# The first 1024 tokens' x: six unconverted transfers by the hardware queue into the own tokens' place, converted by ScalarE and VectorE, in an eight-core hybrid decoder layer

## The chip, the cores and the metric

The kernel runs on the 8 cores of one Trainium2 chip, with no traffic between the cores: each core has its own inputs and outputs. The metric is the device time of the slowest core, in microseconds. Each core has TensorE (matmuls), VectorE, ScalarE, GpSimd and SyncE, which run their own instruction streams and meet at semaphores, and 16 DMA engines. A transfer is issued on a queue: SyncE's (the hardware queue, q1 in the profile) or GpSimd's (the software queue, q0). Only transfers on GpSimd's queue convert the data type on their way in this kernel.

## What is computed

One layer of a hybrid decoder, for 4 prompts of 2048 tokens and 128 samples of 8 tokens, all in f32 at the outside:

```
proj = x @ w_in                                   # 2048 -> 6672 columns
glu_a, glu_b, conv_gate, qkv, dn_gate, beta_in, decay_in, mem_q, mem_gate = split(proj)
# conv group: GLU, causal depthwise conv (31), LayerNorm, silu, gate
# deltanet group: causal conv (4) + silu on q/k/v, l2-normalised q/k, gated delta rule, gated RMSNorm
#   beta = sigmoid(beta_in);  g = -exp(a_log) * softplus(decay_in + dt_bias)
#   S_t = exp(g_t) S_{t-1} + k_t u_t^T,  u_t = beta_t (v_t - exp(g_t) S_{t-1}^T k_t),  o_t = S_t^T q_t
# memory group: cross attention into 256 memory tokens, gate
y = layer_norm(alpha * x + concat(conv, deltanet, mem) @ w_out)
```

The outputs are y for all tokens, the conv states, the delta states and the memory keys and values.

## The kernel before

**Who does what.** Two cores share a prompt. Each core computes y for 1024 prompt tokens of its own and for 128 sample tokens (8 tokens of 16 samples). The delta rule needs the state that the tokens before its own leave behind, so each core first runs the first 1024 tokens of the prompt through the k and v parts of the delta rule (on the first core of a pair these are zeros), and then its own tokens. x of the first 1024 tokens, transposed, is the tile `xP` (128 x 16 x 1027, bf16: 16 blocks of 128 model columns, three columns of history in front); x of the own tokens is `xO` (128 x 16 x 1182, bf16). Both are f32 in DRAM, as `xp` (three pieces of 345, 342 and 340 columns, each 128 x 16 x 345) and `xo` (two halves of 591 columns).

**The order of the work.** All engines walk the same two loops, written out at build time: turn `b` from -2 to 17, and in it 24 slots `j`. Every slot holds a share of three kinds of work. (1) Projections: the chunks (n, x, j) of `CHUNKS`, with n = 0 to 7 for a head of the first 1024 tokens (x = 0, 1 for k and v; j = 0, 1, 2 for the three column pieces), n = 8 to 15 for a head of the own tokens, and so on. A chunk is 16 matmuls of 128 x 345 (L715); in the first turns 4 of them stand in a slot. It writes one of two PSUM banks, so a chunk waits until the chunk before the last has been taken out: by ScalarE's scaled copy (L929, semaphore `s_tap`) and three VectorE operations of the short convolution (L1198, `s_cv`); ScalarE's silu follows (L961), and GpSimd squares the k part (L1356). (2) The decay gates (`decays`), from a thin matmul of x with `wbd` (L622): for the first tokens in slot 10, which needs all of `xP`; for the own tokens in slot 50, which needs `xO`. (3) The delta rule itself, chunk by chunk: a set-up per head (lines L748 to L845 on TensorE) and a chain of small steps (L662 to L683). Behind the loops come the cross-attention and the output projection.

**Weights.** A projection weight block is 1 MiB of f32 in DRAM, 128 x 2048 (`w_blk`), and sits converted in one of four slots (`wsl`). The order per slot is `RING`: slot 0 takes ("P",0,0), then ("P",2,0); slot 1 takes ("P",0,1), then ("P",2,1); slots 2 and 3 begin with ("P",1,0) and ("P",1,1). `load_w` (L210) issues a load on GpSimd's queue once the block before it in its slot is used up.

**The start.** SyncE issues the constants `cb`, `cu` and `pv`, then two `sqkv` loads (needed at n = 8), and then waits for the gates (L560). GpSimd issues everything else (L1277 to L1284), all of it converting f32 to bf16: `w_bd`, the weight (P,0,0), the three pieces of x with one semaphore each, the weights (P,0,1), (P,1,0) and (P,1,1), and the two halves of `xo`. TensorE's chunk (0, 0, j) waits for piece j of x, and the first gates for all three. The order is that of one queue, so what is issued first also lands first.

```
                load_w(e, ("P", 0, 0))
                for i, (c0, c1) in enumerate(((0, 345), (345, 687), (687, NP))):
                    e.dma_start(out=xP[:, :, c0:c1], in_=xp_d[i][:, :, 0:c1 - c0]).then_inc(s_x[i], 16)
                for w in (("P", 0, 1), ("P", 1, 0), ("P", 1, 1)):
                    load_w(e, w)
                for i in range(2):
                    e.dma_start(out=xO[:, :, 591 * i:591 * i + 591], in_=xo_d[i]).then_inc(s_x[3 + i], 16)
```

Of the kernel before, what the change touches and what calls it, by code (L numbers as in the profile page):

```python
# [7 lines left out]
F32 = mybir.dt.float32  # L8
# [19 lines left out]
NP, NO = 1027, 1182  # L28
# [25 lines left out]
def build_nc():  # L54
# [9 lines left out]
    xp_d = din("xp", [3, 128, 16, 345])  # L64
    xo_d = din("xo", [2, 128, 16, 591])
# [88 lines left out]
    with ExitStack() as es:  # L154
        def sem(name):
            return es.enter_context(nc.semaphore(name))
# [18 lines left out]
        xP = region[:, 0:16 * NP].rearrange("p (k n) -> p k n", k=16)  # L175
# [3 lines left out]
        xO = sb(es2, [128, 16, NO], BF)  # L179
# [8 lines left out]
        row4 = pv[:, PV_ROW4:PV_ROW4 + 4]  # L188

        s_const = sem("s_const")  # L190
        s_x = [sem("s_x%d" % j) for j in range(5)]
        s_w = [sem("s_w%d" % i) for i in range(NW)]
        s_pj, s_cpj, s_pfa, s_pfd = sem("s_pj"), sem("s_cpj"), sem("s_pfa"), sem("s_pfd")
        s_act, s_dve, s_pool = sem("s_act"), sem("s_dve"), sem("s_pool")
# [2 lines left out]
        def free_of(e, key, depth):  # L197

            n = PJ[key] - depth
            if n in FREE:  # L200
                by, cnt = FREE[n]
                e.wait_ge(s_pfa if by == "a" else s_pfd, cnt)

        def load_w(e, w):

            i, q = W_SLOT[w]
            if q:
                before = RING[i][q - 1]
                e.wait_ge(s_cpj if before[0] == "C" else s_pj, WEND[before])
            e.dma_start(out=wsl[i], in_=w_blk[W_AT[w]]).then_inc(s_w[i], 16)  # L210
# [31 lines left out]
        nhalf = sb(dl, [128, 8])  # L242
# [29 lines left out]
        half = sb(dl2, [128, 8])  # L272
# [43 lines left out]
        s_sg, s_glu, s_ctap, s_up, s_un, s_chist = (sem("s_c" + x) for x in ("sg", "glu", "tap", "up", "un", "hist"))  # L316
        s_rows0, s_rows, s_rows2 = sem("s_rows0"), sem("s_rows"), sem("s_rows2")
        s_hist = [sem("s_hist%d" % i) for i in range(2)]
        s_init = sem("s_init")

        s_tap, s_cv, s_pre, s_sil, s_sqr = (sem("s_p" + x) for x in ("tap", "cv", "pre", "sil", "sqr"))
        s_qd = [sem("s_pqd%d" % i) for i in range(2)]
# [41 lines left out]
        for c in range(4):  # L364
            s0, w = GLU[c]
# [181 lines left out]
        with nc.Block() as block:  # L547
            @block.sync
            def _(e):
                e.dma_start(out=cb[:], in_=cb_d[:, :]).then_inc(s_const, 16)  # L550
                e.dma_start(out=cu[:], in_=cu_d[:, :]).then_inc(s_const, 16)
                e.dma_start(out=pv[:], in_=pv_d[:, :]).then_inc(s_const, 16)
                for h in range(2):
                    e.dma_start(out=hist[h][:], in_=sqkv[h]).then_inc(s_hist[h], 16)

                e.wait_ge(s_trs, 1)
                for h in range(8):
                    for r in range(3):
                        p = 32 * (h % 4) + r
# [32 lines left out]
                for h in (5, 6, 7):  # L592
                    if h == 6:

                        for c in range(8):
                            e.wait_ge(s_tap, CI[17, c, 0] + 1)
                            out = omv[c // 2].rearrange("m c d -> m (c d)") if c % 2 else omk[c // 2]
# [13 lines left out]
            def _(e):  # L611
                def decays(f, i):
                    bx, by = psb[D_BANK[f][0]], psb[D_BANK[f][1]]
                    tiles = range(NT)[TILES[f]]
                    if i == 0:
                        e.wait_ge(s_wbd, 16)
                        for j in (0, 1, 2) if f == 0 else (3, 4):
                            e.wait_ge(s_x[j], 16)
                        for q, t in enumerate(tiles):
                            for k in range(16):  # L620
                                xt = xP[:, k, 3 + 128 * t:131 + 128 * t] if t < 8 else xO[:, k, O_OWN + 128 * (t - 8):O_OWN + 128 * (t - 7)]
                                ins = e.matmul(out=bx[:, 16 * q:16 * q + 16], lhsT=xt, rhs=wbd[:, k, :], start=k == 0, stop=k == 15)  # L622
                        ins.then_inc(s_bd, 1)
                    elif i == 1:

                        e.wait_ge(s_g3, f + 1)
                        for q, t in enumerate(tiles):
                            tri = cu[:, CU_TRIP:CU_TRIP + 128] if t < 16 else cu[:, CU_TRIS:CU_TRIS + 128]
                            blk = ones_b if t < 16 else cu[:, CU_BLKS:CU_BLKS + 128]
                            for j in range(3):  # L630
                                e.matmul(out=bx[:, 144 + 8 * q:152 + 8 * q], lhsT=tri, rhs=g3[j][:, t, :], start=j == 0, stop=j == 2)
                            for j in range(3):
                                ins = e.matmul(out=bx[:, 216 + 8 * q:224 + 8 * q], lhsT=blk, rhs=g3[j][:, t, :], start=j == 0, stop=j == 2)
                        if f == 1:
                            e.wait_ge(s_g3, 3)
                            for j in range(3):
                                ins = e.matmul(out=bx[:, 288:416], lhsT=ones_b, rhs=gm[j].rearrange("p s h -> p (s h)"), start=j == 0, stop=j == 2)
                        ins.then_inc(s_cum, 1)
                    else:

                        e.wait_ge(s_gp, f + 1)
                        pt = by.bitcast(BF)
                        for r in range(3):
                            ins = e.transpose(out=pt[0:64, 128 * r:128 * r + 128], in_=gp[r][:, 64 * f:64 * f + 64], identity=ident_b)
                        if f == 1:
                            for r in range(3):
                                ins = e.transpose(out=pt[0:8, 384 + 128 * r:512 + 128 * r], in_=gp[r][:, 128:136], identity=ident_b)
                        ins.then_inc(s_gt, 1)

                e.wait_ge(s_const, 48)  # L650
                for b in range(-2, 18):
                    for j in range(24):

                        n, t, r = hop(b, j)
# [35 lines left out]
                        for c, k0, k1 in P_MM.get((b, j), []):  # L690
                            ci = CI[c]
                            if c[0] == 0 and k0 == 0:
                                e.wait_ge(s_x[c[2]], 16)
                            w = ("P", c[0], c[1]) if c[0] < 17 else ("M", c[1] // 2, c[1] % 2)
                            if k0 == 0:
                                wait_w(e, w)
                                if ci >= 2:
                                    f = FROM[ci - 2]
# [13 lines left out]
                            else:  # L712
                                m, c0, n_ = chunk_cols(c)
# [25 lines left out]
                        n, what = a_step(b, j)  # L739
# [13 lines left out]
                        elif what == "D":  # L753
# [11 lines left out]
                            for half_ in range(2):  # L765
                                e.matmul(out=psb[5 + half_][:], lhsT=ident_b, rhs=neg.unsqueeze(1).broadcast_to([128, 4, 128]), start=True, stop=False)
                                for t in range(4 * half_, 4 * half_ + 4):
                                    h = n % 8
                                    p = 0 if n == 16 else 32 * (h % 4)
# [41 lines left out]
                        elif what and what[0] == "L":  # L811
                            k = int(what[1])
                            P, Q, Y = Pb[k % 2], Qb[k % 2], Yb[(k - 1) % 2]
# [34 lines left out]
                        n, p = lanes_later(b, j, 6)  # L848
# [13 lines left out]
            def _(e):  # L862
                o = Own(e, s_act)
                e.wait_ge(s_const, 48)

                def decays(f, i):
                    r, nt = TILES[f], 8 + f
# [25 lines left out]
                for b in range(-2, 18):  # L893
                    for j in range(24):

                        for c in P_END.get(prev(b, j, 1), []):
                            n, x, jj = c
# [15 lines left out]
                            w = CH3[jj][1]  # L913
# [109 lines left out]
            def _(e):  # L1023
                own["dve"] = o = Own(e, s_dve)
                e.wait_ge(s_const, 48)

                def decays(f, i):
                    r, nt = TILES[f], 8 + f
# [246 lines left out]
            def _(e):  # L1275
                o = Own(e, s_pool)
                e.dma_start(out=wbd, in_=w_bd[:, :, :]).then_inc(s_wbd, 16)  # L1277
                load_w(e, ("P", 0, 0))
                for i, (c0, c1) in enumerate(((0, 345), (345, 687), (687, NP))):
                    e.dma_start(out=xP[:, :, c0:c1], in_=xp_d[i][:, :, 0:c1 - c0]).then_inc(s_x[i], 16)  # L1280
                for w in (("P", 0, 1), ("P", 1, 0), ("P", 1, 1)):
                    load_w(e, w)
                for i in range(2):
                    e.dma_start(out=xO[:, :, 591 * i:591 * i + 591], in_=xo_d[i]).then_inc(s_x[3 + i], 16)  # L1284
                e.memset(half[:], 0.5).then_inc(s_init, 1)
                e.memset(nhalf[:], -0.5).then_inc(s_init, 1)
                e.wait_ge(s_init, 2)
                e.wait_ge(s_const, 48)
                n_sqr, n_rm = 0, [0, 0]
                for b in range(-2, 18):  # L1290
# [887 lines left out]
```

## Time and profile before

| | us |
|---|---|
| median of the runs shown | 1355.34 |
| lowest and highest of the runs shown (3) | 1330.32 and 1375.55 |
| the profiled execution | 1329.01 |
| span of its slowest core (core 0) | 1327.5 |
| TensorE busy on that core | 1058.8 (80%) |
| VectorE, ScalarE, GpSimd busy | 844.0, 598.0, 580.8 |

A row of the profile's lines view names the line, the engine, the operation, the tiles (out <- in), shapes and count, then the busy time and the mean of one, then the idle time of that engine just ahead of it and what ended it. `ps` is PSUM, `t` is any SBUF tile, `SPq` and `POOLq` are the queues of SyncE and GpSimd. The profile counts DMA bytes as they are written: a megabyte written by a converting transfer was two megabytes read. A share of DMA above 1 means that packets of one engine overlap.

### The profile page before, as it was taken

To read this page: it belongs to the slowest core of one execution; us is meant where nothing else is said; L and a number is where in the kernel's file an instruction comes from. 1 tells how busy PE (TensorE), PEld (TensorE's weight loads), DVE (VectorE), ACT (ScalarE), POOL (GpSimd) and SP (SyncE) were. 2 spreads that over 40 slices of the span, in tenths; PEclk is the share of its full clock that TensorE was granted. 3 is DMA by queue.
4 is the path that set the end of the run, shared out by engine and by line. 5 is a ranking of instruction groups with operands and counts; after the bars stand their busy time and mean duration, and the time that the engine had idled before them with its cause. 6 is when DMAs were issued, how large, how long until landed. Compare 5 with 4: busy or idle time off the path is not lost. (4 is left out here: it accounts for less than half of the span.)

```text
span 1327.5 us, 33096 instructions; the slowest of 8 cores (1309.5 to 1327.5 us)
## 1 busy us (share of the span) xinstructions
PE 1058.8 (80%) x11234; PEld 632.6 (48%) x11252; DVE 844.0 (64%) x1593; ACT 598.0 (45%) x1420; POOL 580.8 (44%) x629
## 2 busy tenths in 40 slices
PE   1777998878778788888888899889756877599994
PEld 0445554545454454555555555556543445244442
DVE  0244458788766888767687887765441455457776
ACT  0344555444443443454555555555441555323433
POOL 2032157878788686413144242342311002246753
PEclk9787999989989798999999999899978889699998
DMA  9981131140403322222222222322547658868863
GB/s 141 157 143 18 29 56 18 20 73 17 74 3 55 54 38 35 52 38 35 49 39 40 46 43 52 67 38 50 99 83 120 122 94 162 188 222 239 244 212 115
DMA packets 56067, 112.18 MB, mean 85 GB/s; under 512 B 21072, under 2 KB 35792, under 8 KB 53072
## 3 DMA queue, kind: packets, MB, share of 16 engines
q0 software_dynamic: 23712, 66.79, 30.5%
q1 hardware_dynamic: 32192, 43.28, 11.3%
q8 instruction: 95, 1.56, 0.5%
q14 instruction: 68, 0.56, 0.1%
HBM read 156.38 MB, written 21.07 MB: 134 GB/s over the span
## 5 line engine op out<-in xcount | busy, mean ns | idle before, releaser
L715 PE MATMUL ps<-t 128*128 128x345 bf16 (+3 forms) x2496 | 489.7, 340 | 55.9 <-DMA t<-xp 32.8
L715 PEld LDWEIGHTS ps<-t 128*128 128x128 bf16 x2496 | 232.3, 102 | 198.3 <-issue 62.4
L1198 DVE SCALAR_TENSOR_TENSOR t<-ps,t 128x342 f32<-128x342 f32 (+1 forms) x360 | 204.5, 569 | 101.1 <-ACT t L929 85.5
L1249 DVE SCALAR_TENSOR_TENSOR t<-t 128x1024 f32<-128x1024 f32 x120 | 162.4, 1353 | 4.9
L210 POOL DMA_DIRECT2D t<-w_blk x76 | 45.4, 598 | 236.7 <-PE ps L715 161.3
L1660 PE MATMUL ps<-t 128*128 128x512 bf16 x558 | 130.3, 386 | 5.9 <-DVE t L1845 4.3
L1356 POOL TENSOR_TENSOR t<-t 128x342 bf16<-128x342 bf16 (+1 forms) x72 | 65.4, 908 | 156.5 <-ACT t L961 155.0
L1375 POOL TENSOR_SCALAR t<-t 128x128 f32<-128x128 f32 x120 | 99.3, 828 | 14.2 <-POOL t L1377 11.7
L1178 DVE TENSOR_TENSOR t<-ps,t 128x512 bf16<-128x512 f32 x85 | 58.6, 690 | 71.8 <-PE ps L831 70.5
L929 ACT ACTIVATE t<-ps,t 128x342 f32<-128x342 f32 (+1 forms) x120 | 65.8, 549 | 84.5 <-PE ps L715 83.9
L947 ACT CAST t<-t 128x128 bf16<-128x128 f32 x128 | 38.3, 299 | 138.5 <-DVE t L1107 109.5
L1660 PEld LDWEIGHTS ps<-t 128*128 128x128 bf16 x576 | 54.5, 99 | 70.0 <-issue 8.9
L733 PE MATMUL ps<-t 128*128 128x394 bf16 x384 | 83.4, 338 | 4.0 <-ACT t L1008 2.2
L961 ACT ACTIVATE t<-t 128x342 bf16<-128x342 f32 (+1 forms) x120 | 58.8, 490 | 61.0 <-DVE t L1198 60.6
L1377 POOL TENSOR_TENSOR t<-t 128x128 f32<-128x128 f32 x120 | 75.5, 629 | 17.8
L228 PE MATMUL ps<-t 128*128 128x384 bf16 x384 | 72.4, 346 | 5.4 <-PEq L547 5.4
L662 PE MATMUL ps<-t 128*128 128x128 bf16 x120 | 27.5, 229 | 58.2 <-ACT t L947 57.2
L1080 DVE TENSOR_TENSOR t<-ps,t 128x1024 bf16<-128x1024 bf16 x34 | 41.4, 1217 | 33.6 <-PE ps L784 15.0
L1107 DVE SCALAR_TENSOR_TENSOR t<-t,ps 128x128 f32<-128x128 f32 x120 | 40.3, 340 | 33.5 <-PE ps L687 27.6
L1389 POOL TENSOR_TENSOR t<-t 128x2 f32<-128x2 f32 x32 | 22.4, 701 | 79.6 <-DVE t L1257 79.6
L228 PEld LDWEIGHTS ps<-t 128*128 128x128 bf16 x384 | 39.3, 103 | 37.5 <-issue 16.5
L1339 POOL TENSOR_TENSOR t<-t 64x512 bf16<-64x512 bf16 x34 | 43.4, 1276 | 26.5 <-DVE t L1153 23.7
(254 smaller groups left out, 2026.8 us busy)
## 6 DMA issues: line engine op xcount, KB each, us to landing
t<-w_blk POOLq DMA_DIRECT2D x76, 512.0 KB, 5.3
t<-xres SPq DMA_DIRECT2D x18, 512.0 KB, 5.2
t<-sdelta SPq DMA_DIRECT2D x16, 512.0 KB, 7.1
odelta_s<-t SPq DMA_DIRECT2D x16, 512.0 KB, 4.9
y<-t SPq DMA_DIRECT2D x8, 1024.0 KB, 4.6
t<-w_out POOLq DMA_DIRECT2D x3, 2048.0 KB, 28.0
t<-xo POOLq DMA_DIRECT2D x2, 2364.0 KB, 66.6
t<-ck POOLq DMA_DIRECT2D x4, 1024.0 KB, 9.8
```

The source lines that it names most:

```text
L228: ins = e.matmul(out=psb[bank][:, 0:n], lhsT=wt(w)[:, k, :], rhs=xO[:, k, c0:c0 + n], start=k == 0, stop=k == 15)
L715: ins = e.matmul(out=psb[ci % 2][:, 0:n_], lhsT=wt(w)[:, k, :], rhs=m[:, k, c0:c0 + n_], start=k == 0, stop=k == 15)
L733: ins = e.matmul(out=psb[4][:, 0:w], lhsT=wt(("C", c, x))[:, k, :], rhs=xO[:, k, c0:c0 + w], start=k == 0, stop=k == 15)
L929: e.activation(out=acc[CONVN[c] % 2][:, 0:w], in_=bk[:, 3:3 + w], func=AF.Copy, scale=pv[:, PV_QW + 4 * fc + 3:PV_QW + 4 * fc + 4]).then_i ...
L961: e.activation(out=dst[:, 342 * jj:342 * jj + w], in_=acc[CONVN[c] % 2][:, 0:w], func=AF.Silu).then_inc(s_sil, 1)
L1178: e.tensor_tensor(out=Yn[:].rearrange("p t n -> p (t n)"), in0=psb[7], in1=Yb[(k - 1) % 2][:].rearrange("p t n -> p (t n)"), op=ALU.add).t ...
L1198: ins = e.scalar_tensor_tensor(out=av[:, 0:w], in0=bk[:, q:q + w], scalar=pv[:, PV_QW + 4 * fc + q:PV_QW + 4 * fc + q + 1], in1=av[:, 0:w] ...
L1249: o.inc(e.scalar_tensor_tensor(out=hv, in0=src, scalar=cw, in1=hv, op0=ALU.mult, op1=ALU.add))
L1356: e.tensor_tensor(out=dst[:, a0:a0 + w], in0=q[:, a0:a0 + w], in1=q[:, a0:a0 + w], op=ALU.mult).then_inc(s_sqr, 1)
L1375: o.inc(e.tensor_scalar(out=utap[:], in0=usamp[:, :, q:q + 8], scalar1=cw, scalar2=None, op0=ALU.mult))
L1377: ins = e.tensor_tensor(out=hs, in0=hs, in1=utap[:], op=ALU.add)
L1660: ins = e.matmul(out=psb[OB[u]][:], lhsT=mixT[:, k, 128 * ti:128 * ti + 128], rhs=wo[k // 4][:, k % 4, 512 * nb:512 * nb + 512], start=k = ...
```

## The change

x of the first 1024 tokens is no longer converted by its transfer. SyncE issues it in six pieces (three column pieces, each in two halves of 8 of the 16 blocks) as plain f32 transfers, into three places of 2760 f32 columns that lie in `xO`. ScalarE casts pieces 0, 2 and 4 from there into `xP`, VectorE pieces 1, 3 and 5, as the first instructions of their streams behind the constants. The pieces use the three places in turn, so SyncE issues piece 3 when ScalarE has cast piece 0, piece 4 when VectorE has cast piece 1, and piece 5 when ScalarE has cast piece 2. TensorE waits for the casts (`s_xcA`, `s_xcD`) where it waited for the transfers. GpSimd issues (P,0,0) and (P,0,1) at once and then waits for all six casts, since `xo` overwrites the three places; then it issues (P,1,0), (P,1,1) and the two halves of `xo`. The two `sqkv` loads stand behind the x pieces in SyncE's stream.

```diff
@@ names
+        XP_AT = [(0, 345), (345, 342), (687, 340)]
+        xstage = [xO[:].rearrange("p k n -> p (k n)").bitcast(F32)[:, 2760 * i:2760 * i + 2760].rearrange("p (k n) -> p k n", n=345) for i in range(3)]
+
+        def x_piece(q):
+
+            c0, w = XP_AT[q // 2]
+            k0 = 8 * (q % 2)
+            return xP[:, k0:k0 + 8, c0:c0 + w], xstage[q % 3][:, :, 0:w]
@@ sync
                 e.dma_start(out=pv[:], in_=pv_d[:, :]).then_inc(s_const, 16)
+                for q in range(6):
+                    if q == 3:
+                        e.wait_ge(s_xcA, 1)
+                    if q == 4:
+                        e.wait_ge(s_xcD, 1)
+                    if q == 5:
+                        e.wait_ge(s_xcA, 2)
+                    e.dma_start(out=xstage[q % 3], in_=xp_d[q // 2][:, 8 * (q % 2):8 * (q % 2) + 8, :]).then_inc(s_x[q % 3], 16)
                 for h in range(2):
                     e.dma_start(out=hist[h][:], in_=sqkv[h]).then_inc(s_hist[h], 16)
@@ tensor, decays
-                        for j in (0, 1, 2) if f == 0 else (3, 4):
-                            e.wait_ge(s_x[j], 16)
+                        if f == 0:
+                            e.wait_ge(s_xcA, 3)
+                            e.wait_ge(s_xcD, 3)
+                        else:
+                            e.wait_ge(s_x[3], 32)
@@ tensor, chunks
                             if c[0] == 0 and k0 == 0:
-                                e.wait_ge(s_x[c[2]], 16)
+                                e.wait_ge(s_xcA, c[2] + 1)
+                                e.wait_ge(s_xcD, c[2] + 1)
@@ scalar
                 e.wait_ge(s_const, 48)
+                for q in (0, 2, 4):
+                    dst, st = x_piece(q)
+                    e.wait_ge(s_x[q % 3], 16 * (q // 3 + 1))
+                    e.copy(out=dst, in_=st).then_inc(s_xcA, 1)
@@ vector
                 e.wait_ge(s_const, 48)
+                for q in (1, 3, 5):
+                    dst, st = x_piece(q)
+                    e.wait_ge(s_x[q % 3], 16 * (q // 3 + 1))
+                    e.tensor_copy(out=dst, in_=st).then_inc(s_xcD, 1)
@@ gpsimd
                 load_w(e, ("P", 0, 0))
-                for i, (c0, c1) in enumerate(((0, 345), (345, 687), (687, NP))):
-                    e.dma_start(out=xP[:, :, c0:c1], in_=xp_d[i][:, :, 0:c1 - c0]).then_inc(s_x[i], 16)
-                for w in (("P", 0, 1), ("P", 1, 0), ("P", 1, 1)):
+                load_w(e, ("P", 0, 1))
+                e.wait_ge(s_xcA, 3)
+                e.wait_ge(s_xcD, 3)
+                for w in (("P", 1, 0), ("P", 1, 1)):
                     load_w(e, w)
                 for i in range(2):
-                    e.dma_start(out=xO[:, :, 591 * i:591 * i + 591], in_=xo_d[i]).then_inc(s_x[3 + i], 16)
+                    e.dma_start(out=xO[:, :, 591 * i:591 * i + 591], in_=xo_d[i]).then_inc(s_x[3], 16)
```

GpSimd's stream at its start, before the change. A row is a line of the source, an operation and its tiles; `L210` is `load_w`:

```order
L1277 DMA t<-w_bd 128x256
L210 DMA t<-w_blk 128x2048
L1280 DMA t<-xp 128x16x345
L1280 DMA t<-xp 128x16x342
L1280 DMA t<-xp 128x16x340
L210 DMA t<-w_blk 128x2048 x3
L1284 DMA t<-xo 128x16x591 x2
L1285 MEMSET t 128x8
```

And the same place with the change, where `load_w` is L219 and the semaphores an instruction waits for stand behind it:

```order
L1306 DMA t<-w_bd 128x256
L219 DMA t<-w_blk 128x2048 x2
L219 DMA t<-w_blk 128x2048 [waits s_xcA,s_xcD]
L219 DMA t<-w_blk 128x2048
L1314 DMA t<-xo 128x16x591 x2
L1315 MEMSET t 128x8
```

The three x transfers are gone from this queue, (P,0,1) moved to the front, and a wait for all casts stands ahead of (P,1,0), (P,1,1) and `xo`.

ScalarE's first instructions with the change; L954 and L986 are the former L929 and L961:

```order
L889 CAST t<-t 128x8x345 [waits s_const,s_x0]
L889 CAST t<-t 128x8x342 [waits s_x2]
L889 CAST t<-t 128x8x340 [waits s_x1]
L954 ACTIVATE t<-ps,t 128x342 [waits s_pj]
L986 ACTIVATE t<-t 128x342 [waits s_pcv]
```

The three casts stand ahead of the copy that takes out chunk (0,0,0). VectorE's stream begins in the same way, with its three casts ahead of the six L1198 operations of the first two chunks.

## Rows read from the trace of the kernel before

**Rows 1.** The profile's page and view of cores: busy time; span and granted TensorE clock.

```profile
PE 1058.8 (80%) x11234; PEld 632.6 (48%) x11252; DVE 844.0 (64%) x1593; ACT 598.0 (45%) x1420; POOL 580.8 (44%) x629
core 0: 1327.5 us, clock 0.923
core 1: 1309.5 us, clock 0.933
```

**Rows 2.** TensorE's timeline, 0 to 60 us: start, duration, work, [idle before, releaser].

```profile
22.57 4.77 PE L715 MATMUL ps<-t 128*128 128x345 bf16 x16 [22.57 <-DMA t<-xp]
31.98 4.16 PE L715 MATMUL ps<-t 128*128 128x345 bf16 x16 [4.64 <-DMA t<-xp]
41.77 3.60 PE L715 MATMUL ps<-t 128*128 128x343 bf16 x12 [5.62 <-DMA t<-xp]
45.16 3.45 PE L622 MATMUL ps<-t 128*128 128x16 bf16 x128
48.47 4.18 PE L715 MATMUL ps<-t 128*128 128x343 bf16 x16
```

**Rows 3.** Issues with KB written and us from issue to landing, of four windows.

```profile
t<-xp POOLq DMA_DIRECT2D x1, 1360.0 KB, 36.1
t<-w_blk POOLq DMA_DIRECT2D x1, 512.0 KB, 38.1
...
t<-w_blk POOLq DMA_DIRECT2D x1, 512.0 KB, 43.7
...
t<-w_blk POOLq DMA_DIRECT2D x1, 512.0 KB, 35.7
```

**Rows 4.** DMA traffic, 0 to 6 us: GB/s in 40 slices of 0.15 us; queue with MB and share.

```profile
GB/s 0 0 0 0 0 0 0 0 0 0 0 0 0 0 0 19 131 94 94 225 375 413 338 451 289 347 260 178 183 251 285 214 150 90 83 27 27 0 0 27
q1 hardware_dynamic: 432, 0.60, 32.1%
q0 software_dynamic: 149, 0.09, 17.3%
```

**Rows 5.** DMA traffic by queue: of 7 to 44 us, 1210 to 1218 us and 1220 to 1240 us.

```profile
q0 software_dynamic: 6544, 5.51, 109.8%
...
q1 hardware_dynamic: 640, 2.82, 92.3%
...
q1 hardware_dynamic: 1120, 4.65, 85.6%
```

**Rows 6.** Casts from f32 in SBUF to bf16: by shape on ScalarE and VectorE; L1187 by source.

```profile
L1705 ACT CAST t<-t 128x2048 bf16<-128x2048 f32 x8 | 15.1, 1892 | 6.7 <-DMA t<-sdelta 6.7
L947 ACT CAST t<-t 128x128 bf16<-128x128 f32 x128 | 38.3, 299 | 138.5 <-DVE t L1107 109.5 <-DVE t L1109 28.9
L1043 DVE CAST t<-t 128x64 bf16<-128x64 f32 x1 | 0.2, 195 | 0.1
L1187 DVE CAST t<-t x8: 283/283/2157, 941.9 to 977.8; 128x256 bf16<-128x256 f32 x8
```

**Rows 7.** Timeline of all engines, how the second chunk is taken out.

```profile
36.24 0.55 ACT L929 ACTIVATE t<-ps,t 128x342 f32<-128x342 f32 x1 [4.28 <-PE ps L715]
36.96 1.93 DVE L1198 SCALAR_TENSOR_TENSOR t<-ps,t 128x342 f32<-128x342 f32 x3 [5.58 <-ACT t L929]
```

**Rows 8.** Timeline of GpSimd and SyncE: what their queues issue at the start.

```profile
2.31 0.56 POOL L210 DMA_DIRECT2D t<-w_blk  x1
2.85 3.45 POOL L1280 DMA_DIRECT2D t<-xp  x3
6.29 1.61 POOL L210 DMA_DIRECT2D t<-w_blk  x3
7.88 2.29 POOL L1284 DMA_DIRECT2D t<-xo  x2
49.81 0.62 POOL L210 DMA_DIRECT2D t<-w_blk  x1 [9.44 <-PE ps L715]
1.97 0.43 SPq L552 DMA_DIRECT2D t<-pv  x1
```

**Rows 9.** Landing of xo by tile; TensorE's timeline where later loads are needed.

```profile
DMA to landing us min/median/max: 59.4/66.6/73.9
...
67.26 0.75 PE L715 MATMUL ps<-t 128*128 128x345 bf16 x4 [0.59 <-DVE t L1198]
...
108.37 0.75 PE L715 MATMUL ps<-t 128*128 128x345 bf16 x4 [0.70 <-DVE t L1198]
...
112.41 2.79 PE L622 MATMUL ps<-t 128*128 128x16 bf16 x102
```

More of the change, by code:

```diff
@@ L190, in build_nc @@
         s_const = sem("s_const")
-        s_x = [sem("s_x%d" % j) for j in range(5)]
+        s_x = [sem("s_x%d" % j) for j in range(4)]
         s_w = [sem("s_w%d" % i) for i in range(NW)]
@@ L318, in build_nc @@
         s_hist = [sem("s_hist%d" % i) for i in range(2)]
-        s_init = sem("s_init")
+        s_xcA, s_xcD = sem("s_xcA"), sem("s_xcD")
         s_tap, s_cv, s_pre, s_sil, s_sqr = (sem("s_p" + x) for x in ("tap", "cv", "pre", "sil", "sqr"))
@@ L1278, in _ @@
                 load_w(e, ("P", 0, 0))
-                for i, (c0, c1) in enumerate(((0, 345), (345, 687), (687, NP))):
-                    e.dma_start(out=xP[:, :, c0:c1], in_=xp_d[i][:, :, 0:c1 - c0]).then_inc(s_x[i], 16)
-                for w in (("P", 0, 1), ("P", 1, 0), ("P", 1, 1)):
+                load_w(e, ("P", 0, 1))
+                e.wait_ge(s_xcA, 3)
+                e.wait_ge(s_xcD, 3)
+                for w in (("P", 1, 0), ("P", 1, 1)):
                     load_w(e, w)
                 for i in range(2):
-                    e.dma_start(out=xO[:, :, 591 * i:591 * i + 591], in_=xo_d[i]).then_inc(s_x[3 + i], 16)
-                e.memset(half[:], 0.5).then_inc(s_init, 1)
-                e.memset(nhalf[:], -0.5).then_inc(s_init, 1)
-                e.wait_ge(s_init, 2)
+                    e.dma_start(out=xO[:, :, 591 * i:591 * i + 591], in_=xo_d[i]).then_inc(s_x[3], 16)
+                o.inc(e.memset(half[:], 0.5))
+                o.inc(e.memset(nhalf[:], -0.5))
+                o.wait()
                 e.wait_ge(s_const, 48)
```

## The prediction

> **What bounds the kernel now.** I read the cores and the page first. TensorE is busy 80% of the slowest core's span, and no other engine more than 64% [rows 1]: over the kernel as a whole the matmul stream and the chains around it decide, and none of that is touched. The change touches the start alone, so TensorE's timeline there comes next. It does nothing for 22.57 us, and its first three chunks each wait for a transfer of x: 22.57 + 4.64 + 5.62 = 32.8 us of idle time [rows 2]. This is the only place where x of the first tokens is waited for. So the question is when the third chunk (0,0,2) can start, which is now 41.77: from there on TensorE has work and the gates (L622) hang on the same pieces. Everything behind it (the next chunks, the gates, the first head's set-up) is one order of work on the same engines, so I take it that a shift of this start goes through to the end one to one.
>
> What sets 41.77 is the traffic. From 7 to 44 us the software queue writes 5.51 MB at a share of 109.8% of the 16 engines [rows 5]: they are full. That is 5.51 / 37 = 149 GB/s written and, since the data are f32 in DRAM, 298 GB/s read. The issue itself costs nothing there: the last x piece is issued by 6.3 us [rows 8] and lands 36.1 us later [rows 3].
>
> **What the change keeps and moves.** The bytes read do not change: six pieces of 128 x 8 x 345 x 4 bytes are 8.48 MB, as before. What changes is the path (f32 written as it is, on the hardware queue), what is ahead of it, and what follows the landing.
>
> 1. *Start of the flow.* Constants on the hardware queue move from 2.3 us on and are through at about 5.3 us, and the software queue has written only 0.09 MB by 6 us [rows 4], though its first issue is at 1.55 and the weight's at 2.31 [rows 8]. SyncE issues one transfer per 0.4 us, so x piece 0 is issued at 2.4 and flows right behind the constants. The stretch of little traffic is filled: a gain, which appears below as a start of all traffic at 2.3.
>
> 2. *Rate of the plain transfers.* The start of the old trace has nothing like it in size. The nearest rows are the mixed loads and stores of plain f32 near the end: 2.82 MB in 8 us, 352 GB/s, at a share of 92.3% [rows 5]. The lowest such row is 4.65 MB in 20 us at 85.6%, 272 GB/s per full engine time; the 8 us row gives 2.82 / (8 x 0.923) = 382. I take 352 and keep 272 and 382 as ends.
>
> 3. *Bytes ahead of the last piece.* Hardware queue: 0.60 MB of constants [rows 4] and 8.48 of x, 9.08 MB, so 25.8 us at 352 (23.8 to 33.4). Software queue: `w_bd` (0.13 MB read) and now two weights (2.10 MB) beside x, since (P,0,1) is no longer behind it: 2.23 / 298 = 7.5 us. All share the same engines: 2.3 + 25.8 + 7.5 = 35.6. The same sum for the kernel before gives 5.5 + (0.13 + 1.05 + 8.48) / 298 = 37.9, while the third chunk started at 41.77, so landings come up to 3.9 us behind the plain sum (the slowest of 16 engines, and traffic of later issues in between). In the new kernel nothing stands behind x on its queue; I add 2, ends 0 and 3.9. The last piece lands at 37.6 (33.6 to 47.1).
>
> 4. *Three places instead of six.* Piece 3 is issued when piece 0 is cast, while pieces 1 and 2 (2.83 MB, 8 us at 352) still flow. A cast and an issue are under 4 us, so the queue does not run dry. If it did at all three, it would cost 3 x 4 us; I take 0.
>
> 5. *The casts.* A piece is 2760 elements per partition. ScalarE: 1892 ns at 2048 and 299 at 128, so 0.83 ns each, 2.5 us. VectorE: 195 at 64 and 283 at 256, so 0.46 ns each, 1.4 us; the worst of those eight took 2157 ns instead of 283 [rows 6], and at that surplus it would be 3.3. GpSimd only waits at that time, so I take 1.4. ScalarE has piece 4, which lands some 4 us ahead of piece 5, so only VectorE's cast is on the path: +1.4. Cast 5 ends at 39.0.
>
> 6. *What the casts stand in front of.* This is the new wait. Chunk (0,0,2) writes the bank of (0,0,0), so it needs that chunk's copy and three L1198 operations. Now VectorE reaches these only behind its cast of piece 5. ScalarE's 0.55 us copy waits behind its cast of piece 4 and is hidden; VectorE's 1.93 us [rows 7] are not, with 0.1 of semaphore: +2.0. (0,0,2) starts at 41.0, against 41.77: 0.8 us earlier. The chunk behind it, (0,1,0), needs the same of (0,0,1) 3 us later but has 7 us of matmuls and gates in between [rows 2], so nothing there.
>
> 7. *The moved loads.* GpSimd now issues (P,1,0), (P,1,1) and `xo` at 39.0 instead of at 6.8 to 9. (P,1,1) used to land at 7.4 + 43.7 = 51 [rows 3]. Now the queue restarts: about 4 us as at its first start, then 2.10 / 298 = 7 us, so 50, against a first use at 67.26 [rows 9]: 17 us of cover. `xo` (9.68 MB) takes 32.5 more: 83, where it lands at 82.9 now (9.0 + 73.9) and is first needed at 112.41 [rows 9]. The load (P,2,0), issued at 49.81 and landing at 85.5 [rows 3, 8], stays behind `xo` and lands at 86, needed at 108.37 [rows 9]. All hidden, as long as the engines keep 298 GB/s; should the whole slip by over 22 us it would cost one for one. The two `sqkv` loads have hundreds of us.
>
> Sum: -0.8 us on the profiled execution's 1329.0, so 1328. That execution is near the lowest of the runs shown (1330.32), whose median is 1355.34; a median of such runs for the new kernel may lie as high for reasons that the start has nothing to do with, and I let the range reach there. With the ends above, (0,0,2) starts between 33.6 + 3.4 = 37.0 and 47.1 + 5.3 = 52.4, so -5 to +11.
>
> **A rule of the Trainium skill beside the rows.** The Trainium skill's "HBM Reference" (Specifications) gives each of two paired cores about 358 GB/s. The software rows here show 298, well below it, and the 8 us hardware row 352, close. By 358 for all 11.3 MB the last piece would land at 2.3 + 31.6 = 33.9 and the chunk start at 37.3, 4.5 us early: an estimate from that page, and about rival C's time.
>
> **The rivals.**
>
> A (forecast, 0.50): the plain transfers run at about 350, the gain is eaten by the cast, by the wait behind it and by (P,0,1) ahead. (0,0,2) starts between 39 and 43; time 1328.
>
> B (0.25), slower: the engines or the memory do not move f32 any faster than they did when converting. All 11.31 MB at 298 are 38.0 us: landing at 40.3 + 2, cast and bank wait to 45.7, +3.9 us: 1333. For it: the engines are already at a share above 1 with the reading side busy, and the 272 row. Against it: the 352 row. It decides once the hardware rate is under about 340, where the gain of the early start is spent. The Trainium skill's "DMA: Bandwidth & Descriptors" (Issuing engines are not separate DMA queues) says that all queues run on the same 16 engines and interleave; by that rule this rival is what happens.
>
> C (0.17), faster: 382 GB/s and landings with no lag, 37.0, -4.8 us: 1324. For it: the start slices reach 413 and 451 GB/s on the constants [rows 4]. Against it: these last under a microsecond, on one small transfer.
>
> D (0.05): the start shifts, but the end does not follow, since a load or a chain in the first 110 us takes it up: 1329. The 22 us of cover in step 7 speak against it.
>
> E (0.03), slower by more than a measurement can tell: held back, `xo` and the weights behind it run far slower than before and TensorE waits at 108 or 112 us; to cost over 27 us they would have to land 50 us later, at 135.
>
> **How the numbers follow.** About 2% (27 us) is what a measurement of this kernel can tell from no change. A to D all lie within it; only E leaves it upwards. The other sources of more than 2% (a core 18 us from its neighbour within one execution [rows 1]) are not of the change. Faster 0.02, within 0.94, slower 0.04. The likeliest time is 1328; mechanisms give 1324 to 1340, and the range goes from 1318 (C with a spread of cores in its favour) to 1358 (the median of the runs shown, with B).
>
> **What the new profile would show.** The first chunk at about 22.5 (2.3 + 3.43 MB / 352 + 7.5 + 2 + 1.4 = 22.9), the second near 31, the third near 41 and released by VectorE's L1198 operations, not by a transfer or a cast; VectorE's casts 1.4 us, ScalarE's 2.5; hardware traffic about 350 GB/s between 20 and 37 us; `xo` landed by 85 and no wait of TensorE for a transfer between 50 and 115. Wrong would be: first chunk beyond 25 (the weights take more than their share), casts of 3 us or more, a gap in the hardware queue between pieces 2 and 3 (step 4), or a third chunk under 36 (I underrated the plain transfers).

## The result and the profile after

The changed kernel takes 1333.42 us (median of 20 runs, 1330.15 to 1337.24) against 1331.57 for the kernel before (20 runs). The ratio is 1.0022 with a 95% interval of 1.0013 to 1.0032: slower, by 2.9 us, where 0.8 us faster was forecast. Medians of few runs scatter more than that (the three shown at first had 1355.34, since a few executions of any kernel here come out 20 to 50 us longer), so the ratios below, which leave these out, carry the argument.

The page's busy line (core 4, the slowest) hardly moves: ScalarE has 7.4 us of casts more and VectorE 4.8, TensorE works as long as before [rows 1].

```profile
PE 1059.8 (80%) x11252; PEld 631.5 (47%) x11252; DVE 850.2 (64%) x1596; ACT 606.3 (46%) x1423; POOL 576.0 (43%) x626
```

TensorE's timeline on core 0, from the start (start, duration, work, idle before and releaser), answers to [rows 2]:

```profile
26.56 4.07 PE L736 MATMUL ps<-t 128*128 128x345 bf16 x16 [26.56 <-DVE t L1054]
35.60 4.65 PE L736 MATMUL ps<-t 128*128 128x345 bf16 x16 [4.98 <-DVE t L1054]
44.68 3.60 PE L736 MATMUL ps<-t 128*128 128x343 bf16 x12 [4.43 <-DVE t L1227]
48.08 3.66 PE L642 MATMUL ps<-t 128*128 128x16 bf16 x128
```

The first chunk starts 4.0 us later than before, the second 3.6, the third 2.9. The releasers are the ones forecast: VectorE's cast (L1054) for the first two, and the three operations that take out chunk (0,0,0) (L1227) for the third. The timeline of all engines on core 4, the slowest, shows the links of the last piece:

```profile
37.55 2.47 ACT L889 CAST t<-t 128x2720 bf16<-128x2720 f32 x1 [5.76 <-DMA t<-xp]
39.92 0.54 ACT L954 ACTIVATE t<-ps,t 128x342 f32<-128x342 f32 x1
41.56 1.58 DVE L1054 CAST t<-t 128x2720 bf16<-128x2720 f32 x1 [5.86 <-DMA t<-xp]
43.05 1.92 DVE L1227 SCALAR_TENSOR_TENSOR t<-ps,t 128x342 f32<-128x342 f32 x3
...
45.12 3.60 PE L736 MATMUL ps<-t 128*128 128x343 bf16 x12 [4.73 <-DVE t L1227]
```

The piece has landed at 41.5, the cast ends at 43.1, the bank is free at 45.0. Forecast were 37.6, 39.0 and 41.0. So the two links behind the landing are right (1.6 and 2.0 us against 1.4 and 2.0), and the landing is 3.9 us late.

Most of that delay is there before the first chunk. Forecast were starts of 22.9 and 41.0 for the first and third chunks; the means of the eight cores are 26.3 and 44.6, and 25.2 and 43.6 in a second execution. The shortfall is 3.4 and 2.3 us at the first chunk and 3.6 and 2.6 at the third. So look at the first 10 us, by queue, on core 4 of the kernel before and then of the changed one (packets, MB written, share of 16 engines):

```profile
q0 software_dynamic: 338, 0.60, 47.3%
q1 hardware_dynamic: 603, 0.69, 27.1%
...
q1 hardware_dynamic: 468, 0.99, 37.6%
q0 software_dynamic: 226, 0.40, 35.3%
```

With converted data counted twice, 1.89 MB were read before and 1.79 with the change. The means of the cores are 1.91 and 1.93 MB in two executions of the kernel before, 1.88 and 2.01 in two of the changed one. SyncE had issued the first piece of x at 2.4 us, and yet the stretch of little traffic stayed: the earlier issue brought 0.3 us of traffic at most.

The rate behind it did rise. From 12 to 21 us on core 4, in the kernel before, then in the changed one (x beside the two weights), and from 24 to 38 us with x and the two small `sqkv` loads alone:

```profile
q0 software_dynamic: 1942, 1.33, 113.4%
...
q1 hardware_dynamic: 177, 1.78, 59.7%
q0 software_dynamic: 150, 0.54, 40.2%
...
q1 hardware_dynamic: 461, 4.55, 99.1%
```

These are 297 GB/s read before (means of the cores 300 and 293), 318 with both queues (means 323 and 328), and 325 for the plain pieces alone (means 328 and 329), where I had taken 352.

### The profile page after: what moved, and what is told of

It is laid out like the page before. It is cut to its first block and busy times, and to the rows that moved or that the text cites. A ratio compares the mean times of both kernels' runs of the same rounds, so it can differ in the third digit from the quotient of the medians.

```text
span 1332.1 us, 33138 instructions; the slowest of 8 cores (1317.3 to 1332.1 us)
## 1 busy us (share of the span) xinstructions
PE 1059.8 (80%) x11252; PEld 631.5 (47%) x11252; DVE 850.2 (64%) x1596; ACT 606.3 (46%) x1423; POOL 576.0 (43%) x626
## 5 line engine op out<-in xcount | busy, mean ns | idle before, releaser
L1227 DVE SCALAR_TENSOR_TENSOR t<-ps,t 128x342 f32<-128x342 f32 (+1 forms) x360 | 204.5, 569 | 66.2 <-ACT t L954 50.9
L219 POOL DMA_DIRECT2D t<-w_blk x76 | 45.5, 599 | 271.8 <-PE ps L736 156.7
L1690 PE MATMUL ps<-t 128*128 128x512 bf16 x576 | 133.1, 386 | 3.7 <-DVE t L1875 3.7
L954 ACT ACTIVATE t<-ps,t 128x342 f32<-128x342 f32 (+1 forms) x120 | 65.9, 549 | 78.7 <-PE ps L736 78.3
L986 ACT ACTIVATE t<-t 128x342 bf16<-128x342 f32 (+1 forms) x120 | 58.9, 491 | 64.6 <-DVE t L1227 64.3
L1407 POOL TENSOR_TENSOR t<-t 128x128 f32<-128x128 f32 x120 | 75.6, 630 | 18.4 <-POOL t L1405 0.9
L682 PE MATMUL ps<-t 128*128 128x128 bf16 x120 | 27.4, 228 | 61.1 <-ACT t L972 60.8
L1419 POOL TENSOR_TENSOR t<-t 128x2 f32<-128x2 f32 x32 | 22.4, 701 | 76.8 <-DVE t L1286 74.5
L959 ACT ACTIVATE t<-ps,t 128x128 bf16<-128x128 f32 x128 | 46.8, 366 | 17.5 <-PE ps L698 17.4
```

The lines of the kernel that those rows point to most:

```text
L954: e.activation(out=acc[CONVN[c] % 2][:, 0:w], in_=bk[:, 3:3 + w], func=AF.Copy, scale=pv[:, PV_QW + 4 * fc + 3:PV_QW + 4 * fc + 4]).then_i ...
L986: e.activation(out=dst[:, 342 * jj:342 * jj + w], in_=acc[CONVN[c] % 2][:, 0:w], func=AF.Silu).then_inc(s_sil, 1)
L1227: ins = e.scalar_tensor_tensor(out=av[:, 0:w], in0=bk[:, q:q + w], scalar=pv[:, PV_QW + 4 * fc + q:PV_QW + 4 * fc + q + 1], in1=av[:, 0:w] ...
L1407: ins = e.tensor_tensor(out=hs, in0=hs, in1=utap[:], op=ALU.add)
L1690: ins = e.matmul(out=psb[OB[u]][:], lhsT=mixT[:, k, 128 * ti:128 * ti + 128], rhs=wo[k // 4][:, k % 4, 512 * nb:512 * nb + 512], start=k = ...
```

## The experiments

Each table row is one kernel. The third chunk's and the second gates' starts are means of the eight cores' TensorE timelines of one profiled execution, and two executions of the changed kernel lie 1.1 and 1.8 us apart in them; the gates of the own tokens (L622 before, L642 after) stand in slot 50. "Issue wait" is the idle time of TensorE between 86 and 110 us with the reason `issue`, again the mean of the cores.

| kernel | third chunk | gates, slot 50 | issue wait | ratio to before, 95% |
|---|---|---|---|---|
| before (two executions) | 42.2, 42.0 | 112.2, 112.4 | 1.2, 1.5 | 0.9998 (0.9987-1.0008) |
| changed (two executions) | 44.6, 43.6 | 116.7, 114.9 | 2.4, 1.8 | 1.0022 (1.0013-1.0032), 1.0031 (1.0019-1.0044) |
| e1 second weight behind x | 41.0 | 112.5 | 2.3 | 1.0015 (1.0003-1.0028) |
| e2 bank ahead of casts | 41.8 | 113.6 | 2.5 | 1.0019 (1.0005-1.0033) |
| e3 both | 39.6 | 109.3 | 1.6 | 1.0010 (0.9998-1.0022) |
| e5 before, second weight ahead | 45.1 | 113.5 | 0.0 | 1.0023 (1.0009-1.0036) |
| e7 plain on software queue | 42.5 | 114.0 | 1.9 | 1.0021 (1.0012-1.0031) |
| e4 both, weights on landing | 40.2 | 112.1 | 2.6 | 0.9994 (0.9975-1.0013) |
| e8 changed, old rows late | 44.3 | 112.4 | 0.0 | 1.0002 (0.9991-1.0013) |
| e9 e4, old rows late | 40.6 | 108.7 | 0.1 | 0.9965 (0.9951-0.9979) |
| e10 before, old rows late | 42.4 | 110.8 | 0.1 | 0.9984 (0.9973-0.9994) |

**e1: what the second weight costs ahead of x.** The names: `xcA` and `xcD` count the casts.

```diff
-                load_w(e, ("P", 0, 1))
                 e.wait_ge(s_xcA, 3)
                 e.wait_ge(s_xcD, 3)
+                load_w(e, ("P", 0, 1))
```

> The changed kernel with the weight (P,0,1) issued behind the six casts instead of ahead of x; nothing else. Core means of the third chunk's start so far: 42.2 us before the change, 44.6 with it. Theory S (all transfers share one pool of about 300 GB/s read, so each MB ahead of the last x piece counts): 1.05 MB less ahead of it, third chunk 3.5 us earlier at 41.1, ratio to before about 0.999. Rival R (the weight flows in a share that the hardware queue cannot use, the plain path itself is the slow part): third chunk within 1 us of 44.6, ratio still 1.002. Both expect the first use of (P,0,1), about 10 us behind, to stay covered.

The third chunk starts at 41.0, 3.6 us earlier (2.6 to 3.6 by the two executions of the changed kernel). One pool of traffic, as Theory S had it; the weight filled no gap. But the ratio, 1.0015 where 0.999 was expected, came down less than the start.

**e2: what the casts cost by standing ahead of the take-out.** ScalarE casts piece 4 behind its copy of chunk (0,0,0), VectorE casts 3 and 5 behind its three operations on it.

```diff
@@ scalar, vector: the starts
-                for q in (0, 2, 4):
+                for q in (0, 2):
-                for q in (1, 3, 5):
+                for q in (1,):
@@ scalar, behind the scaled copy
+                            if c == (0, 0, 0):
+                                dst, st = x_piece(4)
+                                e.wait_ge(s_x[1], 32)
+                                e.copy(out=dst, in_=st).then_inc(s_xcA, 1)
@@ vector, behind the three operations
+                            if c == (0, 0, 0) and qs == (2,):
+                                for xq in (3, 5):
+                                    dst, st = x_piece(xq)
+                                    e.wait_ge(s_x[xq % 3], 16 * (xq // 3 + 1))
+                                    e.tensor_copy(out=dst, in_=st).then_inc(s_xcD, 1)
```

> The changed kernel, but chunk (0,0,0) is taken out of its bank (ScalarE's copy, VectorE's three operations) ahead of the casts of pieces 3, 4 and 5 instead of behind them. Theory S: TensorE's third chunk waits for the last cast alone and starts 2.0 us earlier, 42.6 in the mean of the cores, ratio to before about 1.000. Rival: the 1.9 us only trade places with a later cast or a wait for the transfer, no gain: 44.6, ratio 1.002.

41.8, where 42.6 was expected: the 2 us of step 6 are real. The ratio, 1.0019 where 1.000 was expected, did not follow. TensorE's timeline on core 0 now names the cast as the releaser:

```profile
42.04 3.27 PE L736 MATMUL ps<-t 128*128 128x343 bf16 x12 [3.06 <-DVE t L1240]
```

**e3: both edits.**

> Both edits of the two runs before in one kernel. Theory S: the two savings add, third chunk at 44.6 - 3.5 - 2.0 = 39.1 in the core mean, 3.1 us ahead of the kernel before, ratio 0.998. Rival R: only the second edit counts, 42.6, ratio 1.000. A third view, that the end does not follow the start (loads or code behind xo decide until 110 us): third chunk at 39 but the ratio stays at or above 1.000.

39.6, 5.1 us ahead of the changed kernel where 5.5 were expected: the two savings add. But the end does not follow: 2.5 us ahead of the kernel before in the start, 3 us ahead at the gates of slot 50, and the ratio is 1.0010 instead of 0.998. The third view in the expectation holds, and so a second loss had to be looked for.

**e5: the weight ahead of x in the kernel before.**

```diff
                 load_w(e, ("P", 0, 0))
+                load_w(e, ("P", 0, 1))
                 for i, (c0, c1) in enumerate(((0, 345), (345, 687), (687, NP))):
                     ...
-                for w in (("P", 0, 1), ("P", 1, 0), ("P", 1, 1)):
+                for w in (("P", 1, 0), ("P", 1, 1)):
```

> The kernel before the change, with the single edit that (P,0,1) is issued ahead of x on GpSimd's queue. Theory S: 1.05 MB more ahead of every x piece, all three chunks 3.3 to 3.5 us later (third at 45.6 in the core mean), ratio 1.0025. Rival R: the start has slack for it, under 1 us, ratio 1.000 to 1.001. It also tells whether a shift of the start goes to the end one to one without any other part of the change.

The first and third chunks come 2.9 us later (25.3 and 45.1 in the core mean, against 22.4 and 42.2), the ratio is 1.0023. This one edit on the old path makes a loss as large as the measured one. Its gates, though, are only 1.3 us late, and its issue wait is 0.0 on all cores, with nothing else changed: TensorE comes later and no longer waits there, so a wait of the kernel before has absorbed part.

**The controls.** Both kernels again, unchanged.

> The kernel before, unchanged, as a control: how far two measurements of one kernel lie apart, in the ratio, in the mean granted clock and at the 17 places where a head's set-up begins. Both theories expect a ratio of 1.000 within 0.001 and places within 1 us. If the second half of the old trace (500 to 930 us) comes out some 2 us later here too, the 2 us that all variants with plain transfers seem to lose there are noise of one execution.

> The changed kernel again, on the same chip and in the same call as the control. Theory S (only the start's shift of 2.5 us counts): mean span of the cores +2.5 us over the kernel before, same mean clock. Rival K (besides the shift, the kernels with plain transfers and casts run at a lower granted TensorE clock later, about 0.922 against 0.925, worth 2 to 3 us): mean span +5, clock lower by 0.002 to 0.003.

The control has a ratio of 0.9998. At the starts of the heads' set-ups the two executions of the kernel before agree within 1 us up to 360 us and differ by 0.8 to 2.5 us later, so the 2 us that the first trace seemed to gain between 500 and 930 us are one execution's. For the changed kernel the mean granted clock over the runs behind the ratio is 0.9233 against 0.9242 for the kernel before, measured beside it, less of a gap than Rival K had; the mean span of the cores is 3.6 us longer, between the 2.5 of Theory S and the 5 of Rival K.

**e7: the queue or the conversion.** The six plain pieces are issued by GpSimd, the rest is e1, except that the two small `sqkv` loads (0.14 MB) stand ahead of x again.

> Run e1 (second weight behind) with the six plain pieces of x issued by GpSimd instead of SyncE, still unconverted and cast by ScalarE and VectorE; the two sqkv loads return to the start. It tells the queue from the conversion. If plain f32 moves faster than converted data whoever issues it: third chunk at 41 to 42, as e1 (41.0). If the gain of e1 was the hardware queue's earlier start (2.3 us against 5.5): third chunk 2 to 3 us later than e1, at 43.5. If the lost clock comes from the hardware queue, this run's mean clock is that of before (0.925); if it comes from casts on the two engines or from the order of what follows, it is 0.922 to 0.924 as in e1.

The third chunk starts at 42.5, 1.5 us later than e1, between the two expectations (41 to 42, and 43.5), so the trace has to tell. On core 4 of e7 the software queue from 12 to 21 us shows

```profile
q0 software_dynamic: 300, 2.96, 98.0%
```

That is 329 GB/s (mean of the cores 324), as much as on the hardware queue, and more than the 293 to 300 read by converting transfers in the same stretch. So plain f32 does move faster than converted data, by about a tenth, and it doesn't matter on which queue.

The first chunk is 0.7 us later than in e1. Much of the rest goes with an issue that took long. GpSimd issues piece 3 when ScalarE has cast piece 0. On core 0 that falls into VectorE's cast of piece 1, on core 4 it is just ahead of it:

```profile
21.21 1.60 DVE L1046 CAST t<-t 128x2760 bf16<-128x2760 f32 x1 [21.21 <-DMA t<-xp]
21.30 1.64 POOL L1307 DMA_DIRECT2D t<-xp  x1 [16.86 <-ACT t L881]
...
20.41 0.54 POOL L1307 DMA_DIRECT2D t<-xp  x1 [15.96 <-ACT t L881]
20.70 1.64 DVE L1046 CAST t<-t 128x2760 bf16<-128x2760 f32 x1 [20.70 <-DMA t<-xp]
```

The queue, from 21.5 to 24.5 us on the same two cores:

```profile
q0 software_dynamic: 64, 0.53, 59.8%
...
q0 software_dynamic: 104, 0.97, 95.8%
```

On cores 0, 1, 3 and 6 the issue fell into the cast and took 1.4 to 1.6 us; their third chunks are 2.0 us behind those of the same cores in e1. On the other four it took 0.54, and they are 1.0 behind. So the hardware queue's earlier start gives 1.0 us at most, and some of that is the 0.14 MB. The clock does not separate the queues either: 0.9229 here against 0.9242 for the kernel before.

**e4: the candidate without a second weight ahead.** e3, and GpSimd issues three weights when piece 4 has landed.

```diff
-                e.wait_ge(s_xcA, 3)
-                e.wait_ge(s_xcD, 3)
-                load_w(e, ("P", 0, 1))
-                for w in (("P", 1, 0), ("P", 1, 1)):
+                e.wait_ge(s_x[1], 32)
+                for w in (("P", 0, 1), ("P", 1, 0), ("P", 1, 1)):
                     load_w(e, w)
+                e.wait_ge(s_xcA, 3)
+                e.wait_ge(s_xcD, 3)
```

> The candidate: e3 (both edits), and GpSimd issues (P,0,1), (P,1,0) and (P,1,1) when piece 4 has landed instead of after the casts, xo still after them. Third chunk as e3 (39.6) or up to 0.5 us later; the weights and xo land some 3 us earlier, so that less stands in front of TensorE's code between 95 and 105 us. Theory S: ratio to before 0.998 to 1.000, at or just below e3's 1.001. Rival K: the same start, but ratio 1.001, as e3.

40.2, and 0.9994 with a wide interval: no difference from before can be told. `xo` lands at 80.8 (core mean; 82.3 before, 86.7 and 84.6 in the changed kernel), and yet the issue wait is 2.6 us: an earlier landing of the loads did not shorten it.

**e8, e9, e10: the second loss.** In the changed kernel on core 0, TensorE's timeline has a hole which the waits name `issue`:

```profile
100.45 0.76 PE L736 MATMUL ps<-t 128*128 128x345 bf16 x4
104.03 0.44 PE L844 MATMUL ps<-t 64*64 64x64 bf16 x16 [2.81 <-issue]
```

The traffic of the same core from 101.5 to 103 us shows a packet of a queue `instruction`; it starts at 101.6, 2.4 us ahead of the matmul, and the one before it was at 84 to 86 us:

```profile
q0 software_dynamic: 17, 0.03, 12.6%
q8 instruction: 1, 0.02, 3.9%
```

That the wait is for TensorE's code is seen in all traces together. The thirteen have 69 such waits between 86 and 110 us, all of them at the same statement of the program (L844 in the changed kernel); 68 of them end 2.2 to 3.0 us after an `instruction` packet has started and one 3.6, however long they lasted (0.25 to 4.1 us).

Ahead of it the engines carry the copy `oconv_old` from DRAM to DRAM and the load `sconv`, both on the hardware queue. From 90 to 98 us on core 0, in the changed kernel and, below, in e8 without the copy:

```profile
q1 hardware_dynamic: 2057, 0.96, 76.5%
...
q1 hardware_dynamic: 2013, 0.24, 21.0%
```

The two thousand small packets are those of `sconv` and stay. The copy is 16 packets of 44 KB, and with it go 0.72 MB and most of the queue's share.

The edit moves that copy some 300 us back, once on the changed kernel (e8), on the candidate (e9) and on the kernel before (e10):

```diff
-                e.dma_start(out=oconv_old[:, :, :], in_=sconv_old[:, :, :]).then_inc(s_odp, 16)
...
                 conv_out(3)
+                e.dma_start(out=oconv_old[:, :, :], in_=sconv_old[:, :, :]).then_inc(s_odp, 16)
```

> The changed kernel, with the copy of the old conv rows (oconv_old, 704 KB from DRAM to DRAM, on SyncE's queue at 85 us) moved behind the last conv output, some 300 us later. In the trace of the changed kernel TensorE waits 2.4 us (core mean; 1.2 to 1.5 before the change) with the reason 'issue' at about 101 us, right behind the tail of xo and the burst of this copy. Theory F (that wait is for TensorE's own code, which comes late because of that traffic, and is the second part of the loss): wait under 1 us, the own tokens' gates 1 to 2 us earlier relative to the third chunk (now 71.4 to 72.1 us behind it), ratio to before 1.001 to 1.002 instead of 1.002 to 1.003. Rival: the copy has no part in it (only xo and the weights behind it do), all numbers as in the changed kernel.

> The candidate e4 (both edits, weights issued on landing) with the same copy moved late. e4 started its third chunk 1.9 us ahead of the kernel before, but waited 2.6 us for 'issue' at about 97 us. Theory F: that wait falls under 1 us and the gates come at 110 to 111 instead of 112.1; ratio 0.998. Rival: as e4, 0.9994, wait still 2.6.

> The kernel before the change with only that copy moved late: what the copy costs without the change. Theory F: 'issue' wait from 1.2-1.5 to under 1 us, ratio 0.999 to 1.000. Rival: 1.000, wait unchanged.

The same place in e8's timeline of core 0 has no hole:

```profile
97.93 0.76 PE L736 MATMUL ps<-t 128*128 128x345 bf16 x4
98.80 0.44 PE L844 MATMUL ps<-t 64*64 64x64 bf16 x16
```

The issue wait is 0.0 on all cores of e8, on seven of eight in e9 (the eighth has 1.1) and 0.4 at most in e10. The gates come 68.1 us behind the third chunk in e8, where they came 71.4 to 72.1 behind it in the changed kernel, so more is gained there than the wait alone (1.8 to 2.4). All three ratios came out lower than Theory F expected. And e9 beats both kernels: third chunk at 40.6, gates at 108.7, ratio 0.9965, some 4.6 us.

These three kernels ran side by side on one chip, and without the code wait the end follows the start. The mean times of the runs behind the ratios are 1327.3 us for e10, the old path; 1329.7 for e8, the changed kernel, whose third chunk is 1.8 us later than e10's; and 1324.9 for e9, whose third chunk is 1.9 us earlier. So +1.8 at the start went with +2.5 at the end, and -1.9 with -2.3. e8's 1.0002 is therefore no draw: against the kernel before with the same copy moved, the changed kernel still loses 2.5 us, about what its later start would give.

What holds the code back is shown only in part. Moving the copy took the wait away in three kernels. But e5 has no wait with the copy in its place, and on cores 5 and 6 of e3 the code's packet starts ahead of the copy's first (94.9 against 95.2 us, 94.6 against 96.7), and TensorE waits 1.4 and 1.7 us all the same. On core 6 of e3, from 94 to 96 us, and TensorE behind it:

```profile
q0 software_dynamic: 55, 0.21, 73.1%
q1 hardware_dynamic: 86, 0.01, 5.2%
q8 instruction: 1, 0.02, 3.0%
...
96.93 0.46 PE L844 MATMUL ps<-t 64*64 64x64 bf16 x16 [1.73 <-issue]
```

So the copy makes the wait longer or likelier, and is not its only cause.

TensorE's timeline on core 4 of e9:

```profile
22.43 3.96 PE L736 MATMUL ps<-t 128*128 128x345 bf16 x16 [22.43 <-DVE t L1058]
31.97 4.31 PE L736 MATMUL ps<-t 128*128 128x345 bf16 x16 [5.58 <-DVE t L1240]
40.65 3.60 PE L736 MATMUL ps<-t 128*128 128x343 bf16 x12 [4.37 <-DVE t L1240]
```

About half of e9's gain is the copy's alone (e10, 0.9984). The other half, 2.3 us, is what the plain path gives once the weight and the bank are out of its way.

## Why the prediction was wrong

The forecast was 1328 and a small gain; the measured effect is +2.9 us. The chain of waits at the start was right. The sign was not, since gain and costs lay within a few us of each other, and the last piece of x landed 2.5 to 3.9 us later than the sum had it. The terms that failed are the early start of the flow (step 1) and the lag (step 3), the rate (step 2) to a lesser part.

- *What bounds the start* held: the third chunk hangs on the last piece of x, and later places move with it.
- *Step 1* failed: the traffic was to start at 2.3 instead of 5.5 us, which with 0.60 MB of constants in the sum is a gain of 1.5 us. By 10 us the changed kernel had read 1.88 and 2.01 MB, the kernel before 1.91 and 1.93: a gain of 0.3 us at most. The first chunk, forecast at 22.9, started at 26.3 and 25.2, beyond the 25 that I had named as a sign of being wrong. The weights do not explain it, since both were in that sum.
- *Step 2* failed in size: plain transfers at 352 GB/s, where 325 to 329 were measured alone and 323 to 328 with the weights beside them. All 11.31 MB at 325 are 34.8 us instead of 33.3, 1.5 us more by the sum; but from the first chunk to the third it was 18.4 and 18.3 us where the forecast has 18.1, so the rate cost less than that. The row taken was a mix of loads and stores over 8 us on one core.
- *Step 3* failed in its lag: I took 2 us instead of the 3.9 of the old trace, because nothing stands behind x on its queue. On core 4 the piece landed 4.4 us behind 2.3 + 34.8, of which 1.5 is step 1's missing gain and 2.9 the lag. Its other part, that (P,0,1) ahead of x costs 1.05 MB's time, held (e1, e5: 2.6 to 3.6 us).
- *Step 4* held: from 17 to 25 us the shares of the two queues add up to 100 to 103% on every core. It was close, though: in e1 and e7 single cores have a gap at that place (61% and 37 to 71% from 21.5 to 24.5 us).
- *Step 5*: 2.5 us on ScalarE, 1.6 on VectorE against 1.4.
- *Step 6* held: 2.0 us forecast, 1.9 and a remainder in the trace; e2 took back 1.8 to 2.8.
- *Step 7* failed in part. No large load was late, as forecast, but TensorE's code was: the wait went from 1.2-1.5 us to 1.8-2.4. I had costed the moved loads by their first uses in the program, and left out that the same engines also carry instructions. `xo` landed at 84.6 and 86.7 us, up to 1.7 later than the bound of 85. The forecast also had no wait for a transfer between 50 and 115 us; there is one of 2 to 4 us at 73 to 76 us, for 2 KB row transfers, but the kernel before has it too (2 to 4 us at 71 to 75).
- *The rivals*: B (the plain path no faster, 1333), with 0.25 given to it, came nearest in time, but by luck. Its mechanism did not happen, as plain data moved about a tenth faster than converted. Its sum had the missing speed where the trace has the missing early start and the lag. C fell: nothing ran at 382.

The Trainium skill's "DMA: Bandwidth & Descriptors" (Issuing engines are not separate DMA queues) says that whoever issues, the same 16 engines carry it. The runs agree: 323 and 328 GB/s with both queues, 324 with plain data on the software queue, 328 and 329 with it on the hardware queue. Its "HBM Reference" (Specifications) has about 358 for each of two paired cores; from 24 to 38 us no core of the changed kernel had more than 336 in either execution, and the measurement decides.

**What stays open.** Where the copy is in its place, the end does not follow the start one to one. e1 and e2 start ahead of the kernel before by 1.2 and 0.3 us and end behind it; e3 is still 3 us ahead at the gates of slot 50, behind the code wait, and gains nothing. Part may be the granted clock: its mean over e1's runs is 0.9220 against 0.9251 for the kernel before, measured beside it, and 1059 us of TensorE work times 0.0031 / 0.925 would be 3.5 us; but e2 and e3, 0.9240 and 0.9241, would lose only 1.1 to 1.3 by it. That the clock is the cause was not tested, nor was e3 with the copy moved. Why the first 10 us carry so little traffic, whichever queue issues it, is open as well.

## What to carry to other kernels

Where a start is bound by traffic, count all bytes ahead of the last one needed, whichever queue issues them, and take the rate from a stretch in which all cores load. A cast or copy at the head of an engine's stream costs twice: its own time, and that of what it stands in front of; put it behind the work that frees the next bank. And look for `issue` waits behind heavy traffic: with a copy that nobody waits for moved away, the wait for code was gone, and that was worth as much (2.1 us) as the best order of the start (2.3). Lastly, compare variants that share such a side effect: e8 looked like a draw against the kernel before, and loses 2.5 us against its own counterpart.

## What the runs showed of the hardware

- With eight cores loading, plain f32 was read at 324 to 329 GB/s per core on either queue, transfers that convert to bf16 at 293 to 300 (12 to 21 us, means of the cores).
- An issue by GpSimd took 0.54 us, and 1.4 to 1.6 when it fell into VectorE's cast of 128x2760 from f32 to bf16 (e7, four cores each).
- TensorE went on 2.2 to 3.0 us after its code's packet had started (68 of 69 waits). With a 704 KB copy from DRAM to DRAM, 16 packets of 44 KB, ahead of it, the waits were 1.2 to 2.6 us in the core mean (0.0 in e5, where TensorE came later); with the copy moved 0.0 to 0.1.
- ScalarE loads a table at its first instruction, 1.28 us, which I had not counted. In the kernel before that was the copy of the first chunk (at 27.4 us on core 0), now it is the first cast: the load begins when the first piece has landed and delays that cast, but no piece behind it:

```profile
18.46 1.28 ACT L889 ACT_TABLE_LOAD   x1 [18.46 <-DMA t<-xp]
19.75 2.50 ACT L889 CAST t<-t 128x2760 bf16<-128x2760 f32 x1
```
